# Another order of queries, gates and first score units ahead of sparse attention in a two-block network

**Trace summary.** How to read it: one execution, slowest core, us unless ns; L and a number is a source line. 1 busy time by engine, 2 the same in 40 slices (tenths; PEclk the granted TensorE clock), 3 DMA queues, 4 the chain that set the end, 5 groups by cost and what they waited for, 6 DMA issues and landing times.

```text
span 2345.6 us, 32063 instructions
## 1 busy us (share of the span) xinstructions
PE 2234.4 (95%) x13601; PEld 1458.6 (62%) x13601; DVE 673.1 (29%) x1413; ACT 336.1 (14%) x865; POOL 11.3 (0%) x36
## 2 busy tenths in 40 slices
PE   4999999999899999999999999999999999689999
PEld 3676777776667664555545444456577766557776
DVE  5662133352310011001101111235422135752222
ACT  3211000321100000000000000111211131431111
POOL 0000000000000000000000000000000000000000
PEclk9989999998899999999999999999999999799999
DMA  9743577510699979998999899922133445004440
GB/s 405 306 189 140 199 311 297 213 75 1 257 425 390 387 298 399 425 425 350 422 425 424 353 423 424 395 106 110 80 122 149 161 161 201 15 29 160 146 150 18
DMA packets 55410, 584.44 MB, mean 249 GB/s; under 512 B 6256, under 2 KB 6640, under 8 KB 8304
## 3 DMA queue, kind: packets, MB, share of 16 engines
q1 hardware_dynamic: 53424, 577.86, 60.9%
q10 hardware_dynamic: 1856, 4.68, 0.5%
HBM read 581.47 MB, written 1.05 MB: 248 GB/s over the span
## 4 chain that ended last, share of the span: by engine, by line
PE 90%; DVE 7%; ACT 1%; issue 1%; DMA 1%; DVEq 0%; SPq 0%; ACTq 0%
PE bank L884 19%; PE bank L1074 16%; PE bank L898 9%; PE bank L1093 6%; PE bank L689 6%; PE bank L715 5%; PE bank L1010 4%; PE bank L854 4%; PE bank L1104 3%; PE bank L1021 2%; PE bank L1037 2%; PE bank L1054 1%; PE bank L1128 1%; PE bank L999 1%; PE bank L672 1%
## 5 line engine op out<-in xcount | busy, mean ns | idle before, releaser
L884 PE MATMUL bank<-h_t,ring 128*128 128x256 f32 x2112 | 466.1, 379 | 0.0
L884 PEld LDWEIGHTS bank<-h_t,ring 128*128 128x128 f32 x2112 | 401.1, 190 | 80.0 <-issue 28.7
L1074 PE MATMUL bank<-ring,scr 128*32 128x256 f32 (+1 forms) x3696 | 342.8, 380 | 0.0
L1074 PEld LDWEIGHTS bank<-ring,scr 128*32 128x32 f32 (+1 forms) x3696 | 198.5, 121 | 128.7 <-issue 36.2
L898 PE MATMUL bank<-ring,proj 128*128 128x512 f32 x528 | 239.2, 596 | 0.2
L1840 DVE SCALAR_TENSOR_TENSOR proj<-bank,cols,proj 128x254 f32<-128x254 f32 (+1 forms) x176 | 76.9, 478 | 344.5 <-ACT proj L2693 339.9
L898 PEld LDWEIGHTS bank<-ring,proj 128*128 128x128 f32 x528 | 100.7, 191 | 101.3 <-issue 96.3
L1980 DVE TENSOR_TENSOR scr<-scr,bank 128x128 f32<-128x128 f32 x105 | 30.2, 287 | 427.7 <-ACT scr L2728 427.7
L689 PE MATMUL bank<-ring,h_t 128*128 128x384 f32 (+1 forms) x448 | 139.3, 472 | 0.2 <-DVE scr L2141 0.2
L715 PE MATMUL bank<-h_t,ring 128*128 128x256 f32 x576 | 129.6, 385 | 3.0 <-DVE proj L1680 3.0
L1093 PE MATMUL bank<-ring,proj 128*96 128x512 f32 x268 | 126.1, 601 | 0.0
(11 more groups left out here) (470 smaller groups left out, 2050.0 us busy)
## 6 DMA issues: line engine op xcount, KB each, us to landing
ring<-in_stream SPq DMA_DIRECT2D x317, 1536.0 KB, 9.6
scr<-in_stream SPq DMA_DIRECT2D x25, 1536.0 KB, 11.7
proj<-in_stream SPq DMA_DIRECT2D x24, 1536.0 KB, 11.6
gate<-in_b_ada ACTq DMA_DIRECT2D x3, 512.0 KB, 10.4
cols<-in_cols SPq DMA_DIRECT2D x1, 1093.5 KB, 6.6
x<-in_x ACTq DMA_DIRECT2D x1, 1024.0 KB, 12.3
out<-x SPq DMA_DIRECT2D x4, 256.0 KB, 2.0
ws<-in_sgu_w ACTq DMA_DIRECT2D x2, 256.0 KB, 10.8
```

The lines of the kernel that those rows point to most:

```text
L884: last = mm(b[:, u * T:(u + 1) * T], w[:, u, k, :], h_t[:, k, :], start=(k == 0), stop=(k == KD - 1))
L1074: last = mm(bank[i % 3][row_:row_ + width, 0:2 * P].rearrange("p (u f) -> p u f", u=2), hg[:, k, lo:lo + width], w[s_][:, :, k, :], start= ...
```

**Timings so far.**

| what | value |
|---|---|
| time, median of 3 (lowest to highest) | 2345.89 us (2342.48 to 2347.05) |
| the profiled execution's own time | 2347.35 us |
| its span | 2345.6 us |
| TensorE busy | 2234.4 us (95%) |
| VectorE busy | 673.1 us (29%) |
| ScalarE busy | 336.1 us (14%) |
| mean granted TensorE clock | 0.971 |
| chain that ended last | PE 90%, DVE 7%, ACT 1%, issue 1%, DMA 1% |

**Task.**

```python
parts = (rms_norm_2(h, kv_norm) @ kv_w).reshape(B, T, 6, 2, 64)
def compress(raw, pe, w1, w2):
    blk = raw[:, idx] + pe[None, None, :, None, :]
    ...
    return jax.nn.gelu(blk @ w1) @ w2
kc = partial_rope(rms_norm_2(kc, kc_gain), positions[:, ends])
proj = xn @ w_in
q = partial_rope(rms_norm_2(proj[..., :HD].reshape(B, T, N_HEADS, dh), q_gain), positions)
gates = jax.nn.sigmoid((proj[..., HD:] + b_gate).astype(jnp.float32)).reshape(B, T, 3, G, HG)
...
o_c = jnp.einsum('bghqk,bgkd->bqghd', p_c, vc_g)      # p_c: softmax over compressed keys
p_s = jax.nn.softmax(jnp.where(m_s, s_s, -jnp.inf))   # selected blocks
p_w = jax.nn.softmax(jnp.where(m_w, s_w, -jnp.inf))   # window
o = g[:, :, 0] * o_c + g[:, :, 1] * o_s + g[:, :, 2] * o_w
return o @ w_out
```

**Patch.** The second product of the compressed keys and values moves between the two halves of the last query set. The queries of the first twelve heads are turned as soon as the first two sets are normalised, and the last four heads later. Score units 0 and 1 come ahead of the gates' product, the compressed values and keys, and the last query turn; VectorE does the last set's norm between the maxima of units 0 and 1. The compressed scores go to bank 2 in place of bank 4, and their normalisation and turning come one unit later. The sigmoid of the gates becomes an exponential of the negative on ScalarE, and a plus one and a reciprocal on VectorE. The squares of the last set have a place of their own.

```diff
@@ TensorE, shared_kv @@
                 queries(1, hidden_turns)
-                queries(2)
-                for t in range(NT):                       # the gates' product (b_wg)
-                    ...
-                g.wait("gelu_ready")                      # the second product of the compressed ones (w2c)
-                ...
-                g.wait("bq_ready")
-                for u in range(NH // 4):                  # the turns of the queries, take("act")
-                    ...
+                queries(2, compressed)                    # compressed(): the product with w2c, now here
+                query_turns(range(3))                     # query_turns(us): g.wait("bq_ready"), then the turns
+                turned_q = made["act"]
+
+                def gates_and_keys():
+
+                    for t in range(NT):
+                        b = take()
+                        for k in range(KD):
+                            last = mm(b[:, 0:48], ym_t[:, k, t * P:(t + 1) * P], col("b_wg", k * 48, 48),
+                                      start=(k == 0), stop=(k == KD - 1))
+                        filled(last)
+                    pe.wait_ge(sems("evacuated"), vc_out[0])
                     b = take()
                     filled(mm(b[:, 0:GRP * HD], spread_c[0:NCMP, :], vcf, start=True, stop=True))
                     g.wait("keys_ready")
...
+                    query_turns(range(3, 4))
@@ TensorE, sparse @@
-                            last = mm(bank[4][:, c0:c0 + 32], q2[:, r, t * P:(t + 1) * P], kc2[:, r // 4, :],
+                            last = mm(bank[2][:, c0:c0 + 32], q2[:, r, t * P:(t + 1) * P], kc2[:, r // 4, :],
...
-                    if u == 1:
-                        pe.wait_ge(sems("cmp_masked"), 2)
...
-                pe.wait_ge(sems("evacuated_act"), made["act"])
+                pe.wait_ge(sems("evacuated_act"), turned_q - 1)
                 scores(0)
-                late_keys()
+                scores(1)
+                gates_and_keys()
                 all_out()
                 cmp_scores()
-                for u in range(len(UNITS) + 3):
-                    if 0 < u < len(UNITS):
+                for u in range(2, len(UNITS) + 3):
+                    if u < len(UNITS):
                         scores(u)
-                    if 2 <= u < len(UNITS) + 2:
+                    if u < len(UNITS) + 2:
                         turn(u - 2)
-                    if u == 2:
+                    if u == 3:
                         turn_cmp()
@@ VectorE, query_stats and shared_kv @@
+                    at_ = 0 if s < 2 else 6144            # the squares of set 2 lie at scr[:, 6144:]
...
                 query_norms(1)
-                queries_out(2)
-                ...
                 g.done(v.tensor_copy(pev, ones1), "bq_ready")
+                queries_out(2, (0,))
                 for dst in (kc, vc):
                     out_of(v.tensor_copy(dst, full()[0:NCMP, 0:P].rearrange("p (g v) -> p g v", g=GRP)))
...
                 rstd_of(NCMP, 2, 1.0 / HD)
+                queries_out(2, (1,))
                 head_norm(kc, kc, NCMP, GRP, 0, row("kc_g"), None)
                 rope(kc, NCMP, GRP, 2)
...
+                def keys_rest():
+
+                    query_stats(2)
+                    query_norms(2)
+                    g.done(v.tensor_copy(pev, ones1), "bq_ready")
+                    for t in range(NT):
+                        out_of(v.tensor_tensor(gts[:, t, :], full()[:, 0:48], row("b_bg"), ALU.add))
+                    g.done(v.tensor_copy(pev, ones1), "kv_in")
+                    ...
@@ VectorE, sparse @@
-                g.wait("gates_ready")
...
                 maxes(0)
+                keys_rest()
+                maxes(1)
+                g.wait("gates_ready")
+                g.done(v.tensor_scalar(gts, gts, 1.0, None, ALU.add))
+                g.done(v.reciprocal(gts, gts))
+                scaled(0)
                 dve.wait_ge(sems("cmp_scores"), 1)
...
-                for u in range(len(UNITS) + 4):
-                    if 0 < u < len(UNITS):
+                for u in range(2, len(UNITS) + 4):
+                    if u < len(UNITS):
                         maxes(u)
-                    if u == 0:
+                    if u == 3:
+                        ...
+                    if u <= len(UNITS):
+                        scaled(u - 1)
+                    if u < len(UNITS) + 2:
+                        turned(u - 2)
+                    if u == 2:
                         g.wait("cmp_exp")
                         ...
@@ ScalarE @@
             query_squares(1)
             root(P, 12)
-            query_squares(2)
-            g.wait("kv_in")
-            g.done(a(gts, gts, ACT.Sigmoid), "gates_ready")
-            root(P, 8)
-            root(NCMP, 2)
-            for u in range(NH // 4):
-                a(q2[:, 2 * u:2 * u + 2, :], full()[:, :].rearrange("p (k t) -> p k t", k=2), ACT.Copy
-                  ).then_inc(sems("evacuated_act"), 1)
+            root(NCMP, 2)
+            query_squares(2)
+            queries_turned(range(3))                      # the copies to q2, one for each turn
...
+            root(P, 8)
             exps(0)
+            queries_turned(range(3, 4))
+            g.wait("kv_in")
+            g.done(a(gts, gts, ACT.Exp, scale=-1.0), "gates_ready")
+            exps(1)
             g.wait("cmp_in")
             g.done(a(pc3, pc3, ACT.Exp), "cmp_exp")
-            for u in range(1, len(UNITS) + 2):
+            for u in range(2, len(UNITS) + 2):
```

More of the change, by code:

```diff
@@ L1346, in hidden_turns @@
                         filled(last)
-                queries(1, hidden_turns)
-                queries(2)
-                for t in range(NT):
[L1351 to L1355, removed]
-                g.wait("gelu_ready")
[L1357 to L1364, removed]
@@ L1365, in shared_kv @@
-                vc_out = made["dve"]
-                g.wait("bq_ready")
-                for u in range(NH // 4):
[L1368 to L1374, removed]
@@ L1376, in late_keys, with compressed @@
-                def late_keys():
-                    pe.wait_ge(sems("evacuated"), vc_out)
+                vc_out = [0]
+                def compressed():
+                    g.wait("gelu_ready")
+                    for which in range(2):
+                        b = take()
+                        for gg in range(GRP):
+                            for m in range(2):
+                                last = mm(b[0:NCMP, gg * HD:(gg + 1) * HD],
+                                          hidv[:, 2 * which + m, gg * NCMP:(gg + 1) * NCMP],
+                                          col("w2c", (which * 2 + m) * HD, HD), start=(m == 0), stop=(m == 1))
+                        filled(last)
+                    vc_out[0] = made["dve"]
@@ new lines, in query_turns @@
+                def query_turns(us):
+                    g.wait("bq_ready")
+                    for u in us:
+                        b = take("act")
+                        for i in range(2):
+                            for t in range(NT):
+                                r = 2 * u + i
+                                last = nc.tensor.transpose(b[:, (2 * i + t) * P:(2 * i + t + 1) * P],
+                                                           qkv[:, t, 2048 + r * P:2048 + (r + 1) * P], ident[:, :])
+                        filled(last)
@@ new lines, in shared_kv @@
+                queries(1, hidden_turns)
+                queries(2, compressed)
[3 more added lines that the diff above has]
+                    for t in range(NT):
+                        b = take()
+                        for k in range(KD):
+                            last = mm(b[:, 0:48], ym_t[:, k, t * P:(t + 1) * P], col("b_wg", k * 48, 48),
+                                      start=(k == 0), stop=(k == KD - 1))
+                        filled(last)
+                    pe.wait_ge(sems("evacuated"), vc_out[0])
@@ L1386, in late_keys, with sparse @@
                     filled(last)
-                return late_keys
-            def sparse(late_keys):
+                    query_turns(range(3, 4))
+                return turned_q, gates_and_keys
+            def sparse(turned_q, gates_and_keys):
                 def cmp_scores():
@@ L1499, in _ @@
             norm_t()
-            sparse(shared_kv())
+            sparse(*shared_kv())
             all_out()
@@ L2302, in query_stats @@
                     nh = 6 if s < 2 else 4
+                    at_ = 0 if s < 2 else 6144
                     g.wait("ssq_ready")
-                    g.done(v.tensor_reduce(ssq[:, 0:2 * nh], scr[:, 0:2 * nh * HD].rearrange("p (n v) -> p n v", v=HD),
+                    g.done(v.tensor_reduce(ssq[:, 0:2 * nh], scr[:, at_:at_ + 2 * nh * HD].rearrange("p (n v) -> p n v", v=HD),
                                            AX, ALU.add))
@@ L2412, in shared_kv @@
                 g.done(v.tensor_copy(kcdup.rearrange("p g (r n) -> p g r n", r=2),
```

(69 more changed lines are left out.)

**After the run.** The kernel needs nearly the same time, 0.22% less.

| what | before | after |
|---|---|---|
| time, median of 11 each (lowest to highest) | 2340.05 us (2336.76 to 2347.05) | 2334.06 us (2331.12 to 2342.56) |
| the profiled execution's own time | 2347.35 us | 2331.12 us |
| its span | 2345.6 us | 2329.3 us |
| mean granted TensorE clock in it | 0.971 | 0.979 |

The ratio is 0.9978, with a 95% interval of 0.9967 to 0.9988: the change saves 5.1 us of 2340, between 2.8 and 7.7 us (the two medians alone differ by 6.0). The forecast was a saving of 8 us from 2345.89, which was the median of three executions; over eleven the kernel before has a median of 2340.05. The executions that were profiled lie at opposite ends: before's is above all the unprofiled ones of its kernel, after's is the shortest of its eleven. So the two spans differ by 16.3 us, three times what the change is worth, and the trace must be read piece by piece.

A forecast was written before the change was run, and what follows sets the result against it. VectorE's serial chain was taken as the limit: 13.6 us idle, less 3.1 staying and 1.2 added gate work, gives 9.3; less 1.3 for TensorE's clock, about 8 off 2345.9 gives 2338 us, range 2334 to 2342.

The forecast's parts named there:

- VectorE's chain bounds the stretch: Between the last query product and the end of the score units, VectorE's serial chain is the limit, not TensorE.
- two waits: TensorE's 6.22 us until the last query set is normalised, then VectorE's 4.67 us until the compressed scores end.
- the last set's norm done while TensorE makes the compressed scores: The last set's norm, the gates and unit 1's maxima were to come while TensorE computes the compressed scores.
- the idle time that stays: Of VectorE's 13.6 us idle, 1.2 us stays for the first scores and the root, 1.9 us for the compressed scores' end.
- a low clock: 1.3 us off the saving: TensorE's granted clock is 0.50 in the window before, so its turns and values can delay VectorE.
- the gain reaches the end: Behind the stretch nothing waits for a DMA, so the whole 8 us saving shows in the kernel's time.
- The gates: Plus one and reciprocal add an estimated 1.2 us on VectorE; dropped sigmoid and root tables were inside waits already counted.
- The feared loss: TensorE keeps half clock over some 60% of the unit loop, adding about 11 us: 2349 us; chance of slower 0.04.

**Why the prediction was right in kind and too high in size.**

**The main cause.** The change lets VectorE work while it used to wait. The measured saving is 5.1 us (ratio 0.9978, 0.9967 to 0.9988). With short turns of the identity added to TensorE's waits in both orders, its clock in the stretch was 0.91 and 0.90, and the new order made the stretch 5.4 us shorter (93.09 to 87.73 us). VectorE's waits for the roots fell there from 4.4 to 2.4 us, for the compressed scores from 3.9 to 1.9, for the product that spreads the compressed values from 2.3 to nothing, for the exponentials of the compressed scores from 0.7 to nothing.

**The forecast time: held, with luck.** The measured 2334.06 us lies in the forecast 2334 to 2342 by 0.06 us. The forecast took 8 us from 2345.89, a median of three; eleven executions of the kernel before gave 2340.05. A start that was 5.8 us too high and a saving that was 3 us too large partly cancelled.

**That VectorE's chain bounds the stretch: right.** Both parts of the change carry the saving. With the scores and maxima of unit 1 alone put back behind the compressed scores, VectorE's wait for these went from 1.94 to 4.47 us, and the time was 0.9993 of before (0.9981 to 1.0006). With the query turns alone put back behind the last set's norm it was 0.9993 as well (0.9983 to 1.0002), and the new unit order alone, put into the kernel before, gave 0.9988 (0.9978 to 0.9997). These intervals overlap with that of the whole change, so the times do not divide the saving. In the traces, one for each kernel, less two waits whose length went with the clock (for a query product that was not moved, and ahead of unit 4), the stretch is 6.0 us shorter with the whole change, 3.7 without the unit order and 2.9 without the early turns.

**Two readings that missed.** The forecast said that two waits make most of VectorE's 13.6 us of idle time, and one of them is TensorE's wait of 6.22 us for the last set's norm. That one is not VectorE's: through most of it VectorE was making the norm, and stood only 2.35 us, for a root. What VectorE lost by the late turns came behind them, as in the 2.65 us for the product that spreads the compressed values. The forecast also had the last set's norm done while TensorE makes the compressed scores. It cannot be, as they need the last query turn and this needs the norm: in the trace after, the norm ended at 1996.48 us and the compressed scores began at 1999.55. What ran beside them was unit 1's maxima, the gates' plus one and reciprocal, and the scaling of unit 0.

**What was mis-sized: the idle time that stays.** The forecast let 3.1 of the 13.6 us stay and took off 1.3 us more for a low clock. First, 1.8 us of the 13.6 are the short gaps between instructions, which this order did not remove: the listed waits in those windows sum to 11.8 us. Second, the waits left are larger. In the trace after, with a mean clock of 0.979, they are 2.0 us for the first scores, 0.3 and 0.4 for two roots, 0.3 for the gates, 1.9 for the compressed scores and 0.4 ahead of unit 4, 5.3 in all. In the same order with the gates by sigmoid, in an execution with a lower clock, they are 1.2, 0.3 and 0.4, 1.7 (gates and compressed values), 3.0 and 2.6, 9.2 in all. Set against before's waits (11.8 and 1.85 ahead of unit 4), and less the 1.0 us of gate arithmetic where it exists, that gives 7.4 and 4.5 us; the traces show 7.5 (9.2 less the 1.7 us of the unmoved product, which ran at a better clock) and 4.7. The measured 5.1 us lies between.

**Where the low clock enters.** The forecast named the turns and values behind the first units as what can hold VectorE up, but took the clock of a single trace for the kernel's. In the kernel before, VectorE waits ahead of unit 4 as well:

```profile
2039.24 0.70 DVE L2431 TENSOR_TENSOR bank<-bank,cneg 128x512 f32<-128x512 f32 x1 [1.85 <-PE bank L1412]
```

With the change the wait is made in another way. The turned compressed probabilities are copied behind unit 3's maxima, so TensorE waits for that copy with unit 0's values, and unit 4's scores stand behind them; in the trace after:

```profile
2019.35 0.44 PE L1462 MATMUL bank<-scr 128*64 128x128 f32 x4 [2.14 <-DVE scr L2501]
```

VectorE's wait is 0.4 to 0.5 us in both orders where unit 4's scores and most of the values ran at full clock. Where they ran at half clock it is 1.85 us in the old order and 2.34 and 2.64 in the new one. The clock differs between executions already ahead of the change: VectorE's wait for one and the same query product, which no run moved, was 2.8 us in four traces, two of them with the added turns, and 4.5 us in four. The Trainium skill, "TensorE: Matmul & The Clock Gate", section "What's actually happening", says of the start of a kernel that the number of matmuls at the low clock differs between runs of one kernel; no run here profiles one kernel twice, but two kernels with the same code up to that product, the changed one and its variant with the sigmoid, differ in it (2.78 and 4.48 us), which agrees.

**That the gain reaches the end: right.** Behind the stretch the trace after took 272.6 us and before's 271.7, as TensorE's last turns and values ran partly at half clock in it. That is not the change: of all eight traces four show 271.6 to 271.7 us and four 272.6 to 272.7, with either order in both groups.

**The gates: right.** Plus one and reciprocal took 0.21 and 0.75 us where 1.2 was estimated. The dropped table loads paid nothing that can be measured: with the sigmoid back, and without that arithmetic, the time is 0.9980 of before. The Trainium skill, "ScalarE: Activation LUTs", section "What ACT_TABLE_LOAD costs", gives about 1283 ns for the load itself; the trace agrees, with 1.28 us. Its drain of about 1380 ns is not seen here: the load started 0.01 us after the copy ahead of it had ended.

**The feared loss did not come.** The fear was that TensorE's half clock lasts into the unit loop, over some 60% of it. In the trace after, the loop's first scores and turns still ran at half clock (eight turns took 1.97 us where eight at full clock take 1.09), and its last 37.8 us at 1.00. With the sigmoid back the clock was 0.59 for the first 18 us behind the compressed scores, which showed in the 2.64 us ahead of unit 4, and 0.99 over the 34.4 us that followed.

**What to carry to other kernels.**

Where a chain on one engine bounds a stretch, move into each of its waits work that is already ready, and count what stays: the gaps between instructions, the waits of the new order, and the wait that the moved part makes elsewhere. Count only the waits of that engine: another engine's wait is not its idle time. Before summing idle time from one trace, look at the clock of each window, and compare only traces, or parts of them, in which the same unchanged instructions took the same time. Where a saving is a few microseconds and the intervals of the times overlap, price a part by its stretch in the traces and not by the time with that part taken out.

**What the runs showed of the hardware.**

Executions of one kernel on one core differed by 11 us (2331.12 to 2342.56), and the shortest had a mean granted clock of 0.979 where the longest had 0.971, so a few microseconds in one trace are not evidence. Some 50 turns of the identity in TensorE's waits took the changed kernel from 0.9978 of before (0.9967 to 0.9988) to 0.9956 (0.9939 to 0.9973, four executions), and 60 of them in the kernel before brought nothing (1.0003, 0.9992 to 1.0014), although the traces show the stretch's clock at 0.90 and 0.91 where it had been 0.88 and 0.81. The compressed scores, 32 products of 32 columns, ran at half clock (0.50) for 7.04 us in the changed kernel even so; in the kernel before with the added turns they took 6.27 us, at 0.57.
